# Prompt sparse attention: deeper staging of the jobs, fused mask and maximum, scaling on the pool engine, compressed branch computed once

### What does this kernel compute?

```python
s = jnp.einsum('btghd,bcgd->bghtc', qg, kcmp).astype(jnp.float32) * scale
ok = ((jnp.arange(nc) + 1) * CMP_BLOCK - 1)[None, :] <= q_pos[:, None]
p_cmp = jnp.where(ok, jax.nn.softmax(jnp.where(ok, s, NEG_INF), axis=-1), 0.0)
o_cmp = jnp.einsum('bghtc,bcgd->btghd', p_cmp.astype(q.dtype), vcmp)
...
o_slc = jnp.einsum('bghtk,bgtkd->btghd', jax.nn.softmax(s, axis=-1).astype(q.dtype), vg)
...
p_w = jax.nn.softmax(jnp.where(okw, s, NEG_INF), axis=-1)
o_win = jnp.einsum('bghtk,bkgd->btghd', p_w.astype(q.dtype), win_v)
g = gate.reshape(B, Tq, NSA_KV_HEADS, NSA_GROUP, 3)
o = o_cmp * g[..., 0:1] + o_slc * g[..., 1:2] + o_win * g[..., 2:3]
```

### What was edited?

Each job goes through more stages on more engines: its scores, the mask with maximum in one fused instruction per head and branch, the exponentials, the scaling on the pool engine (one instruction per head), the turning, the copies of the turned weights (one half on ScalarE, one on VectorE), and the values one step after the turning. There are three buffers of weights and two of turned weights. The compressed branch is computed for both chunks at the start. Scores and values alternate between the two heads of a job. The causal constant is widened by 128 columns of zeros, and a scratch tensor of an earlier phase moves into the shared region.

```diff
...
-    c["causal"] = np.where(t <= s, 0.0, NEG)
+    c["causal"] = np.concatenate([np.zeros((P, P)), np.where(t <= s, 0.0, NEG)], 1)
...
-        own_rows = early.enter_context(scratch(nc, "own_rows", [64 + OWN, CMPH]))
...
+        own_rows = shared[0:64 + OWN, at:at + CMPH]
...
-            pr = cut(shared, spare + KT * P, 2, 4, SEQ)
-            hst = isb("hst", [P, 2, 4, 4])
-            pT = cut(shared, spare + KT * P + 8 * SEQ, 2, 4, P)
...
+            three, pair = cut(shared, spare + KT * P, 2, 4, SEQ), cut(shared, spare + KT * P + 8 * SEQ, 2, 4, P)
+            third, second = isb("third", [P, 4, SEQ]), isb("second", [P, 2, 4, P])
+            pr = [three[:, 0, :, :], three[:, 1, :, :], third]
+            pT = [pair, second]
+            hst = isb("hst", [P, 3, 4, 4])
+            pcT = isb("pcT", [P, NCH, P])
...
-                        for hh in range(2):
-                            pp = slice(64 * hh, 64 * hh + 64)
-                            for br in range(2):
+                        for br in range(2):
+                            for hh in range(2):
+                                pp = slice(64 * hh, 64 * hh + 64)
                                 mm = pe.matmul(ch.bank[2 * (n % 2) + hh][:, br * K:(br + 1) * K], qr[pp, t, c * CH:(c + 1) * CH], kv[pp, 4 + 4 * br + t // 4, 0:K],
...
-                            mm.then_inc(s["cs_done"], 1)
...
-                            pe.wait_ge(s["cp_done"], c + 1)
-                            pe.wait_ge(s["copied"], 2 * n)
-                            pe.transpose(ch.bank[4][:, 0:P], pc[:, :], ch.c("ident")).then_inc(s["cpt_done"], 1)
-                            pe.wait_ge(s["cpt_copied"], c + 1)
...
-                        pe.wait_ge(s["scaled"], n + 1)
+                    def turn(n):
+                        c, t = jobs[n]
                         for hh in range(2):
+                            pe.wait_ge(s["scaled"], 2 * n + hh + 1)
                             if n:
-                                pe.wait_ge(s["copied"], 2 * (n - 1) + hh + 1)
+                                pe.wait_ge(s[f"copied_{hh}"], n)
...
-                                    mm = pe.transpose(ch.bank[4 + hh][:, at * P:(at + 1) * P], pr[:, n % 2, 2 * hh + br, kt * P:(kt + 1) * P], ch.c("ident"))
+                                    mm = pe.transpose(ch.bank[4 + hh][:, at * P:(at + 1) * P], pr[n % 3][:, 2 * hh + br, kt * P:(kt + 1) * P], ch.c("ident"))
                             mm.then_inc(s["turned"], 1)
...
+                    def values(n):
+                        c, t = jobs[n]
                         out = ch.bank[6 + t // 4][:, (t % 4) * P:(t % 4 + 1) * P]
-                        pe.matmul(out, vbd[:, t, :], pcT[:, :], start=True, stop=False, skip_group_check=True)
+                        if n == 0:
+                            pe.wait_ge(s["cpt_copied"], 1)
+                        if c:
+                            pe.wait_ge(s["o_copied"], t // 4 + 1)
                         for hh in range(2):
-                            pp = slice(64 * hh, 64 * hh + 64)
...
-                            mm.then_inc(s["pv_done"], 1)
+                            pe.wait_ge(s[f"copied_{hh}"], n + 1)
+                        for br in range(2):
+                            for kt in range(c + 1):
+                                for hh in range(2):
+                                    pp = slice(64 * hh, 64 * hh + 64)
+                                    pe.matmul(out[pp, :], vtok[:, kt, 2 * br + t // 4, 64 * hh:64 * hh + 64], pT[n % 2][:, hh, br * (c + 1) + kt, :],
+                                              start=(br == 0 and kt == 0), stop=False, skip_group_check=True)
+                        pe.matmul(out, vbd[:, t, :], pcT[:, c, :], start=False, stop=True, skip_group_check=True).then_inc(s["pv_done"], 1)
...
+                    scores(0)
+                    for c in range(NCH):
+                        for h2 in range(NH):
...
+                            mm = pe.matmul(ch.bank[6 + h2 % 2][:, at:at + NCP], q[q2, t2, c * CH:(c + 1) * CH],
+                                           kcn[q2, t2 // 4, DB * NCS:], start=True, stop=True)
+                    mm.then_inc(s["cs_done"], 1)
+                    scores(1)
+                    for x in range(2, len(jobs) + 3):
+                        if x < len(jobs):
+                            scores(x)
+                        if x == 2:
+                            pe.wait_ge(s["cp_done"], 1)
+                            for c in range(NCH):
+                                mm = pe.transpose(ch.bank[6][:, 2 * P + c * P:2 * P + (c + 1) * P], pc[:, c, :], ch.c("ident"))
+                            mm.then_inc(s["cpt_done"], 1)
+                        if x - 2 < len(jobs):
+                            turn(x - 2)
+                        if x >= 3:
+                            values(x - 3)
 
...
+                        act.wait_ge(s["turned"], 2 * n + 1)
+                        if n >= 2:
+                            act.wait_ge(s["pv_done"], n - 1)
+                        act.activation(pT[n % 2][:, 0, 0:w, :].rearrange("p a t -> p (a t)"), ch.bank[4][:, 0:w * P], ACT.Copy).then_inc(s["copied_0"], 1)
+
+                    def out(n):
+                        c, t = jobs[n]
+                        f = t // 4
+                        act.wait_ge(s["pv_done"], n + 1)
+                        act.activation(oT[:, 4 * f:4 * f + 4, c * CH:(c + 1) * CH], ch.bank[6 + f][:, :].rearrange("p (a t) -> p a t", a=4),
+                                       ACT.Copy).then_inc(s["o_copied"], 1)
...
+                    for x in range(len(jobs) + 4):
+                        if 2 <= x < len(jobs) + 2:
+                            copy(x - 2)
+                        if x >= 4 and (x - 4) % 4 == 3:
+                            out(x - 4)
+                        if x < len(jobs):
+                            c, t = jobs[x]
+                            K = CH * (c + 1)
+                            act.wait_ge(s["shifted"], x + 1)
+                            for m in range(4):
+                                act.activation(pr[x % 3][:, m, 0:K], pr[x % 3][:, m, 0:K], ACT.Exp, scale=SCALE,
+                                               bias=hst[:, x % 3, 1, m:m + 1], accum_out=hst[:, x % 3, 2, m:m + 1]).then_inc(s["exp_done"], 1)
...
+                @s["block"].gpsimd
+                def _(pool):
+                    for n, (c, t) in enumerate(jobs):
+                        K = CH * (c + 1)
+                        pool.wait_ge(s["factored"], n + 1)
...
+                            part = pr[n % 3][:, 2 * hh:2 * hh + 2, 0:K]
+                            pool.tensor_tensor(part, part, hst[:, n % 3, 3, 2 * hh:2 * hh + 2].unsqueeze(2).broadcast_to((P, 2, K)), ALU.mult).then_inc(s["scaled"], 1)
...
+                    def masked(n):
                         c, t = jobs[n]
-                        j, K = n % 2, CH * (c + 1)
+                        j, K = n % 3, CH * (c + 1)
+                        dve.wait_ge(s["s_done"], n + 1)
+                        if n >= 3:
+                            dve.wait_ge(s["turned"], 2 * (n - 2))
+                        for m in range(4):
+                            hh, br = divmod(m, 2)
+                            ins = dve.tensor_tensor_reduce(pr[j][:, m, 0:K], ch.bank[2 * (n % 2) + hh][:, br * K:(br + 1) * K], ch.c("causal")[:, 2 * P - K:],
+                                                           1.0, NEG, ALU.add, ALU.max, hst[:, j, 0, m:m + 1])
+                        step(ins)
+                        step(dve.tensor_scalar(hst[:, j, 1, :], hst[:, j, 0, :], -SCALE, None, ALU.mult), s["shifted"])
...
-                        step(dve.tensor_tensor(factor, factor, gate, ALU.mult))
-                        step(dve.tensor_tensor(pr[:, j, :, 0:K], pr[:, j, :, 0:K], hst[:, j, 3, :].unsqueeze(2).broadcast_to((P, 4, K)), ALU.mult), s["scaled"])
...
+                        step(dve.tensor_tensor(factor, factor, gate, ALU.mult), s["factored"])
+
+                    def copy(n):
+                        c, t = jobs[n]
+                        w = 2 * (c + 1)
+                        dve.wait_ge(s["turned"], 2 * n + 2)
+                        if n >= 2:
+                            dve.wait_ge(s["pv_done"], n - 1)
+                        dve.tensor_copy(pT[n % 2][:, 1, 0:w, :].rearrange("p a t -> p (a t)"), ch.bank[5][:, 0:w * P]).then_inc(s["copied_1"], 1)
...
-                            sv = ch.bank[2 * j + hh][:, 0:2 * K].rearrange("p (b k) -> p b k", b=2)
-                            dst = pr[:, j, 2 * hh:2 * hh + 2, :]
-                            if c:
-                                dve.tensor_copy(dst[:, :, 0:CH], sv[:, :, 0:CH]).then_inc(s["moved"], 1)
-                            dve.tensor_tensor(dst[:, :, K - CH:K], sv[:, :, K - CH:K], ch.c("causal").unsqueeze(1).broadcast_to((P, 2, CH)), ALU.add).then_inc(s["moved"], 1)
```

(133 more changed lines are left out.)

1 line of the change is left out of this document (added).

### What did one profiled run look like?

How to read it: one execution, slowest core, us unless ns; L and a number is a source line. 1 busy time by engine, 2 the same in 40 slices (tenths; PEclk the granted TensorE clock), 3 DMA queues, 4 the chain that set the end, 5 groups by cost and what they waited for, 6 DMA issues and landing times. The chain is left out here.

```text
span 2766.3 us, 44498 instructions
## 1 busy us (share of the span) xinstructions
PE 2318.2 (84%) x17640; PEld 2102.9 (76%) x17640; DVE 1440.1 (52%) x2408; ACT 1068.9 (39%) x1944; POOL 56.6 (2%) x44
## 2 busy tenths in 40 slices
PE   6898678999696387869997954699979996779998
PEld 6786555999694387669997944499978784539998
DVE  3353645654563734376545464765453435637645
ACT  3321434543343222155434422555343314426533
POOL 0000000000000000100000041100000000000000
PEclk9999798999898687689999977799999997789999
DMA  6631645455241000134543400345435425165552
GB/s 235 213 103 45 213 167 182 160 167 163 83 147 68 5 2 2 66 111 163 165 160 115 160 31 31 135 160 168 161 114 209 154 87 198 66 225 171 166 163 86
DMA packets 109405, 361.01 MB, mean 131 GB/s; under 512 B 12820, under 2 KB 13716, under 8 KB 105748
## 3 DMA queue, kind: packets, MB, share of 16 engines
q1 hardware_dynamic: 106900, 354.02, 38.5%
q10 hardware_dynamic: 2304, 4.20, 0.4%
HBM read 346.20 MB, written 28.61 MB: 135 GB/s over the span
## 5 line engine op out<-in xcount | busy, mean ns | idle before, releaser
L306 PE MATMUL bank<-uh,parts 128*128 128x288 f32 x1856 | 554.3, 299 | 30.1 <-DVE ul L360 30.1
L598 DVE TENSOR_TENSOR parts<-ring,parts 128x1024 fp32r<-128x1024 f32 x328 | 401.0, 1224 | 338.1 <-ACT parts L528 338.1
L307 PE MATMUL bank<-ul,parts 128*128 128x288 f32 x1856 | 550.3, 297 | 0.0
L308 PE MATMUL bank<-uh,parts 128*128 128x288 f32 x1856 | 548.5, 296 | 0.0
L528 ACT ACTIVATE parts<-ring 128x1024 fp32r<-128x1024 f32 x328 | 345.8, 1058 | 494.3 <-issue 241.8
L306 PE MATMUL bank<-hidden_high,parts 128*128 128x288 f32 x1280 | 383.1, 299 | 35.7 <-DVE hidden_low L652 35.7
L307 PE MATMUL bank<-hidden_low,parts 128*128 128x288 f32 x1280 | 381.2, 298 | 0.0
L308 PE MATMUL bank<-hidden_high,parts 128*128 128x288 f32 x1280 | 379.6, 297 | 0.0
L306 PEld LDWEIGHTS bank<-uh,parts 128*128 128x128 f32 x1856 | 350.8, 189 | 31.9 <-DVE ul L360 31.5
L308 PEld LDWEIGHTS bank<-uh,parts 128*128 128x128 f32 x1856 | 352.2, 190 | 0.0
L307 PEld LDWEIGHTS bank<-ul,parts 128*128 128x128 f32 x1856 | 351.2, 189 | 0.4
(11 more groups left out here) (519 smaller groups left out, 3430.4 us busy)
## 6 DMA issues: line engine op xcount, KB each, us to landing
ring<-in_wts SPq DMA_DIRECT2D x428, 512.0 KB, 3.5
xp<-in_cmp SPq DMA_DIRECT2D x112, 256.0 KB, 3.0
raw<-in_slc SPq DMA_DIRECT2D x64, 256.0 KB, 3.9
shared<-in_slc SPq DMA_DIRECT2D x64, 256.0 KB, 3.9
out_win_out<-in_win SPq DMA_DIRECT2D x16, 1016.0 KB
raw<-in_winT SPq DMA_DIRECT2D x8, 1024.0 KB, 7.7
shared<-in_winT SPq DMA_DIRECT2D x8, 1024.0 KB, 7.0
w<-in_w SPq DMA_DIRECT2D x2, 2048.0 KB, 8.1
```

The source lines that it names most:

```text
L306: pe.matmul(out, wh, src_h(k), start=(start and k == 0), stop=False)
L307: pe.matmul(out, wh, src_l(k), start=False, stop=False)
L308: mm = pe.matmul(out, wl, src_h(k), start=False, stop=(stop and k == 7))
L598: dve.tensor_tensor(parts[:, n % NHIGH, 1, :], ring(ch, first + n), parts[:, n % NHIGH, 0, :].bitcast(F32), ALU.subtract).then_inc(s["spli ...
```

### What were the times without the change?

| | |
|---|---|
| time, median of 3 runs | 2759.64 us (2757.7 to 2763.08) |
| profiled execution | 2768.13 us, its span 2766.3 us |
| busy: TensorE, VectorE, ScalarE, pool | 2318.2, 1440.1, 1068.9, 56.6 us |
| phase of prompt attention, layer 0 | 279.0 to 378.4 us of the span |
| the same phase, layer 3 | 2309.0 to 2409.5 us of the span |

### What was predicted before the run?

The prediction took latency inside jobs as the bound, TensorE next. Its terms (14 us start, eight jobs at 3.0, eight at 4.2, 3 to drain) gave 75 us against 99; two phases save about 49: 2711 us, between 2690 and 2732.

### What happened to the run time?

Change in run time: -2.2%.

The changed kernel takes 2697.98 us (median, 2696.89 to 2702.83) against 2758.67 us for the kernel before (2756.42 to 2763.08): a ratio of 0.9781, 95% interval 0.9764 to 0.9799, some 61 us faster. The profiled execution has a span of 2695.1 us. The profiled execution of the kernel before, at 2768.1 us, lay some 9 us above its median, so differences between the two traces come out larger than 61 us: the two phases of prompt attention, counted here from the issue of a phase's first transfer to that of the next phase, went from 100.2 and 100.5 us to 66.3 and 65.8, together 68.5 us less.

What follows compares the result with a forecast made beforehand.

Steps and rivals of the forecast that it cites:

- what bounded the jobs: Prompt attention before the change: latency inside each job, as scaling, turning, copying and values wait for one another; TensorE next.
- The sum: One phase after: 14 us start, eight jobs at 3.0, eight at 4.2, 3 us to drain: 75 us against 99.
- The 4.2 us put down for a second-chunk job: Time forecast for each of eight second-chunk jobs in a phase after the change.
- the 3.75: TensorE's forecast need in us for a second-chunk job at full clock, against 4.6 at a granted 0.81.
- the compressed branch: Computed once: the middle stretch of some 10 us nearly disappears, against about 3.5 us more compressed scores at the start.
- VectorE's relief: In second-chunk jobs, scaling moves to the pool and four instructions become fused ones; VectorE then needs about 3.4 us a job.
- The pool's half: Scaling on the pool engine: about 1.05 us for each half, 2.1 us a second-chunk job.
- the feared slowing of the pool beside VectorE: Pool at half speed or less, a job 7 us and more, about 2775 us; any slower result had chance 0.03.
- The fused instruction: Four per second-chunk job on VectorE, replacing separate maximum and mask or copy instructions, estimated at 0.5 us for 256 elements.

### Why the prediction came out as it did

The prediction said 2711 us, between 2690 and 2732, and faster; the kernel took 2698 us. Direction and range held, and the gain of 61 us was more than the 49 us forecast. That the range held does not speak for the mechanism: the change brings several edits at once, and the time could not tell which of them counted.

**Main cause, outright.** Two bounds stood one behind the other in the sixteen jobs of each phase. First, there were only two buffers of weights, so VectorE could not mask a job before TensorE had turned the weights of the job two earlier. A third buffer alone, in the kernel before, brought it from 2760 to 2733.9 us. Behind it stood VectorE's own work, 4.58 us for a second-chunk job without a gap. With the fused mask on top of the third buffer the kernel took 2719.4 us, and TensorE ran without gaps among the second-chunk jobs. These two edits make 42 of the 61 us. The reverse agrees: the changed kernel with mask and scaling put back on VectorE as they were, and everything else kept, took 2734.1 us, 33 of the 61 us lost. No run has the fused mask without the third buffer.

**The step that failed: what bounded the jobs.** The prediction said that scaling, turning, copying and values waiting for one another inside a job were the limit, with TensorE next behind it. The limit was the loop through the two buffers, across jobs, and VectorE came next. Moving the values one step later as well, in the kernel before, gave nothing over the third buffer (2737.1 against 2733.9 us). The profile before had shown the loop: in the second-chunk stretch VectorE's instructions waited 9.3 us for TensorE's turning. Its busy times had shown the next bound too: in that stretch VectorE was busy for 32.2 us, and TensorE's 37.0 us at a clock of 0.81 are some 30 us at full clock.

**The size that failed: the jobs.** The sum had 24 us for eight first-chunk jobs and 33.6 for eight second-chunk jobs; they took 21.5 and 28.8 us. With 13.9 us up to the first turning, for which 14 were forecast, and 2.1 to drain, the phase is 66 us, where 75 were forecast. The 4.2 us put down for a second-chunk job lay between TensorE's 4.6 at a clock of 0.81 and 3.75 at full clock; the clock there was 1.00, and a job took 3.74 us. That the 3.75 was met so closely is in part luck: taking the two heads in turn shortens the value products of such a job from 1.58 to 1.09 us, and the sum had no term for it. With the heads one after another a job takes 4.17 us at full clock; that this is the 4.2 of the sum is chance as well.

**Right in kind, too large: the compressed branch.** Some 10 us between the chunks against 3.5 us more at the start were forecast for each phase, which is 13 us for two. The branch computed once, alone in the kernel before, took the time to 2751.6 us, 8 us less, and layer 0's phase from 100.2 to 95.0 us.

**Partly right: VectorE's relief.** The pool's half took 1.04 us, where 1.05 were forecast, and the feared slowing of the pool beside VectorE didn't come. But with the scaling back on VectorE the changed kernel took 2701.6 us, not told apart from the 2698.0 of the changed kernel; with the mask unfused instead, 2715.4 us. Each of the two stands in part for the other: both undone cost 33 us, more than the 2 and 15 of each alone. The fused instruction, put at 0.5 us, took 0.42 us, with the next one 0.35 us behind it, so that VectorE's own work came to some 2.8 us for a second-chunk job instead of the 3.4 forecast.

**Not additive: the later step of the values.** It gave nothing in the kernel before, where VectorE's 4.58 us bound the job with it and without it. In the changed kernel, with half of the copies on VectorE behind a later mask, values in the step of the turning took it to 2771.5 us. These two times fit with a condition for the new order of VectorE rather than a gain with a price of its own; no run has the changed kernel with both copies on ScalarE.

What is left of the gain, 19 us beyond the third buffer and the fused mask, holds the branch computed once (8 us alone) and the alternating heads (4 us, with overlapping intervals). The clock may have a part in it, which no run sets apart. With the third buffer and the fused mask alone the granted clock fell again at the second compressed branch and was 0.51 for 10 us (317 to 327 us); in the changed kernel, which has no such stop, it was 1.00 from 297 us to the end of the jobs. The rest isn't divided further, and parts that depend on each other needn't add up.

### What carries over to other kernels?

When two engines each wait for the other in every job, look for the buffer through which they do so, and count a third one before a deeper reordering: here it was worth 26 us in a few lines, and the later step of the values on top of it nothing. Behind each bound work out the next engine's time for one job from its rows, since that sets how much the first edit can give. A copy moved to another engine takes its place in that engine's order of work; the consumer must then come late enough, which here was worth 72 us.

### What did the runs show of the hardware?

- TensorE's waits can be paid twice. With the values in the step of the turning TensorE was busy for 23.5 of 30 us among the first-chunk jobs, with a wait of 1.2 us in each job, and the clock granted there was 0.50 (1.2 GHz). In the changed kernel it was busy for 19.2 of 20 us in such jobs, at a mean of 0.91. The same 514 records were busy for 77.8 us in the one phase and 58.6 in the other. But waits don't settle it by themselves: with the third buffer alone TensorE was busy for 17.4 of 20 us there, at 0.97.
- Nor does full work bring the full clock at once. With the heads one after another TensorE was busy for 8.00 of 8.00 us among the first-chunk jobs at a clock of 0.50, and it rose to 1.00 only some 24 us after the start of the phase, against 17.4 us in the changed kernel (in layer 3's phase about 27 against 17). Of the 5.5 us by which layer 0's phase was longer, 2.6 lie among these jobs, whose value products were as short as in the changed kernel once the clock was 1.00.
- In second-chunk jobs, value products that write 64 rows of the output go faster when the two halves alternate: 16 records in 1.09 us instead of 1.58, at a clock of 1.00 in both. In first-chunk jobs eight such records took 0.66 us in either order. The score products, which read 64 partitions, gained nothing: eight records in 1.13 and 1.14 us. The Trainium skill, "TensorEngine Tiling (Array Packing)", under "Key Properties", says that different tiles can run weight loads and matmuls in parallel. The trace agrees for the values of second-chunk jobs in part, by a factor of 1.45, and shows no gain for those of first-chunk jobs or for the scores.
- The pool's product of 128x512 took 1040 ns beside a VectorE that was busy for 17.4 of 28 us, and 1045 ns in another phase of the kernel before, where VectorE was busy for 0.4 of 8.1 us. The Trainium skill, "SBUF — State Buffer", under "SBUF: two separate sides", says that a VectorE instruction with two inputs in SBUF and a pool instruction that reads SBUF lock each other out. Here VectorE's large instructions read PSUM and at most one tile of SBUF, and the trace shows no slowing, which agrees with it; no large instructions of the two kinds meet in this phase.
